# In the double slabs of a decoder step: DVE's work in another order, the forms' sums on DVE, the products in another order

**Profile.** How to read it: one execution, slowest core, us unless ns; L and a number is a source line. 1 busy time by engine, 2 the same in 40 slices (tenths; PEclk the granted TensorE clock), 3 DMA queues, 4 the chain that set the end, 5 groups by cost and what they waited for, 6 DMA issues and landing times.

```text
span 1286.9 us, 23663 instructions
## 1 busy us (share of the span) xinstructions
PE 1231.6 (96%) x9878; PEld 1189.2 (92%) x9878; DVE 884.5 (69%) x1519; ACT 465.3 (36%) x578; POOL 241.3 (19%) x325
## 2 busy tenths in 40 slices
PE   5999998899999999999989899999999999999897
PEld 5979995578999999999989899999999999999897
DVE  5468897776365688566678864556666966656985
ACT  5242336652243234233233453334323432222432
POOL 1101002135223222122220220033222302122100
PEclk9999999999999999999989999999999999999997
DMA  6573312023043213323212332122322132321131
GB/s 222 166 126 134 130 34 81 1 88 114 1 154 99 84 49 135 110 85 99 83 66 73 104 132 99 66 98 67 115 92 89 66 132 83 99 83 66 66 105 67
DMA packets 36432, 121.05 MB, mean 94 GB/s; under 512 B 8968, under 2 KB 10312, under 8 KB 31976
## 3 DMA queue, kind: packets, MB, share of 16 engines
q1 hardware_dynamic: 31576, 107.68, 25.7%
q0 software_dynamic: 2048, 10.54, 2.4%
q10 hardware_dynamic: 2704, 1.35, 0.4%
HBM read 115.94 MB, written 3.61 MB: 93 GB/s over the span
## 4 chain that ended last, share of the span: by engine, by line
PE 79%; DVE 12%; issue 5%; ACT 2%; POOL 1%; DMA 0%; DVEq 0%; SPq 0%; ACTq 0%; POOLq 0%
PE ps L1546 12%; PE ps L1547 12%; PE ps L1549 12%; PE ps L1226 4%; PE ps L1571 4%; PE ps L1572 4%; PE ps L1573 4%; PE ps L1229 4%; PE ps L1227 3%; PE ps L1093 2%; PE ps L1094 2%; PE ps L1096 2%; DVE ul L2153 2%; PE ps L1498 2%; PE ps L1175 2%
## 5 line engine op out<-in xcount | busy, mean ns | idle before, releaser
L1546 PE MATMUL ps<-xh,uh 128*128 128x260 f32 x1408 | 368.5, 283 | 0.0
L1547 PE MATMUL ps<-xl,uh 128*128 128x260 f32 x1408 | 367.8, 283 | 0.0
L1549 PE MATMUL ps<-xh,ul 128*128 128x260 f32 x1408 | 282.7, 282 | 0.0
L1546 PEld LDWEIGHTS ps<-xh,uh 128*128 128x128 f32 x1408 | 265.6, 189 | 0.1
L1547 PEld LDWEIGHTS ps<-xl,uh 128*128 128x128 f32 x1408 | 265.0, 188 | 0.1
L893 ACT ACTIVATE uh<-rawb 128x1024 fp32r<-128x1024 f32 (+1 forms) x148 | 151.5, 1029 | 245.2 <-PE ps L1549 148.6
L1549 PEld LDWEIGHTS ps<-xh,ul 128*128 128x128 f32 x1408 | 216.8, 188 | 0.0
L2153 DVE TENSOR_TENSOR ul<-rawb,uh 128x1024 fp32r<-128x1024 f32 (+1 forms) x148 | 176.2, 1194 | 58.5 <-ACT uh L893 58.2
L1571 PE MATMUL ps<-h_ring,uh 128*128 128x260 f32 x560 | 161.5, 288 | 15.0 <-DVE res L2240 15.0
L1572 PE MATMUL ps<-h_ring,uh 128*128 128x260 f32 x560 | 160.5, 287 | 0.0
L1573 PE MATMUL ps<-h_ring,ul 128*128 128x260 f32 x560 | 160.3, 286 | 0.0
(11 more groups left out here) (360 smaller groups left out, 2242.9 us busy)
## 6 DMA issues: line engine op xcount, KB each, us to landing
rawb<-in_wblocks SPq DMA_DIRECT2D x120, 512.0 KB, 3.5
w_raw<-in_wstream SPq DMA_DIRECT2D x26, 1024.0 KB, 5.1
rawb<-in_wblocks SPq DMA_DIRECT2D x16, 384.0 KB, 3.6
res<-in_x_t SPq DMA_DIRECT2D x4, 520.0 KB, 7.8
out_y<-yt SPq DMA_DIRECT2D x8, 260.0 KB, 2.2
tab<-bias_by_distance SPq DMA_DIRECT2D x16, 128.0 KB
wor<-in_wstream SPq DMA_DIRECT2D x4, 512.0 KB, 5.8
wm<-in_sgu_w ACTq DMA_DIRECT2D x1, 512.0 KB, 3.4
```

Source lines behind the costliest of these rows:

```text
L1546: pe.matmul(out[h], wh, xh[:, k, cols], start=(k == 0), stop=False)
L1547: pe.matmul(out[h], wh, xl[:, k, cols], start=False, stop=False)
L1549: ins = pe.matmul(out[h], wl, xh[:, k, h * HT:(h + 1) * HT], start=False, stop=(k == 7))
```

**Old kernel.**

- time, median of 3 runs: 1288.14 us (1287.69 to 1289.79)
- time of the profiled execution: 1288.63 us
- its span: 1286.9 us
- TensorE busy: 1231.6 us (96%), mean granted clock 0.985
- DVE busy: 884.5 us (69%)
- ACT busy: 465.3 us (36%)
- GpSimd (POOL) busy: 241.3 us (19%)

**Task.**

```python
D_MODEL = 1024; D_FF = 2816; FFN_CONV = 3

def causal_dwconv(x, buf, w, b):
    width = w.shape[0]
    t = x.shape[1]
    full = jnp.concatenate([buf.astype(x.dtype), x], axis=1)
    y = b
    for j in range(width):
        y = y + w[j] * full[:, j:j + t]
    return y, full[:, t:]

def conv_ffn(hn, buf, w_up, cw, cb, w_down):
    g, u = split_cols(hn @ w_up, (D_FF, D_FF))
    gc, new_buf = causal_dwconv(g, buf, cw, cb)
    return (jax.nn.gelu(gc) * u) @ w_down, new_buf

def reference(...):
    for layer in range(DEPTH):
        ...
        out, buf = conv_ffn(rmsnorm(yp, norm_ffn[layer]), zeros, *fw)
        yp = yp + out
```

**Change tried.** In a down slab behind an up slab, DVE makes the next unit's low part first and then the up slab's work, in five pieces over the steps 0, 1, 3, 4 and 6 instead of three over 0, 2 and 5. The sums of forms move from GpSimd to DVE, in all slabs. The products come in the order P1, P2, Q5, P6, Q3, P7, Q4; banks and their waits stay as they are. ACT's steps and the waits that name a product by its place follow suit. At the end of layer 0, `fill_in_c(3)` moves from step 1 to step 3.

```diff
-PRODUCTS = ("P1", "P2", "P6", "Q5", "P7", "Q3", "Q4")
+PRODUCTS = ("P1", "P2", "Q5", "P6", "Q3", "P7", "Q4")
...
 ACT, ffn_step
-                if g is not None and j == (0 if kind == "up" else 1):
+                if g is not None and j == (0 if kind == "up" else 2):
                     act.wait_ge(conv_done, layer * NF + g + 1)
                     act.activation(t1[:], t1[:], ACT.Gelu_apprx_tanh).then_inc(gel_done, 1)
-                if g is not None and g % 2 and j == (1 if kind == "up" else 4):
+                if g is not None and g % 2 and j == (1 if kind == "up" else 5):
                     act.wait_ge(hf_sum, HF_SUM + (layer * NF + g + 1) // 2)
                     act.activation(h_forms(g // 2, 0), fs[:], ACT.Copy).then_inc(h_hi, 1)
...
 DVE: evacuate_up ends with the line below, the rest of it becomes convolve
                 tt(fs[:, 2 * r:2 * r + 2, :], u, halves(rstd[:]), ALU.mult).then_inc(ev_dve, 1)
+
+            def convolve(d):
+
+                kind, layer, f, _ = DS[d]
+                r, fg = f % 2, layer * NF + f
                 dve.wait_ge(ev_dve, EV_DVE + EV[d, "gate"])
                 dve.wait_ge(st_in, fg + 1)
...
+            def form_sums(layer, f):
+
+                dve.wait_ge(h_ready, layer * NF + f + 1)
+                ch.link(tt(fs[:, 4, :], fs[:, 1, :], fs[:, 3, :], ALU.subtract))
+                tt(fs[:, 1, :], fs[:, 0, :], fs[:, 1, :], ALU.subtract)
+                ch.link(tt(fs[:, 5, :], fs[:, 4, :], fs[:, 0, :], ALU.subtract))
+                tt(fs[:, 6, :], fs[:, 2, :], fs[:, 5, :], ALU.add).then_inc(hf_sum, 1)
...
 DVE, ffn_step
                         if g is not None:
                             evacuate_up(d - 1)
+                            convolve(d - 1)
                     if j == 1 and g is not None:
                         gated(d - 1)
-                elif g is not None:
+                        if g % 2:
+                            form_sums(layer, g)
+                for n in low_at(FIRST[d] + j):
+                    unit_low(n)
+                if kind == "down" and g is not None:
                     if j == 0:
                         evacuate_up(d - 1)
-                    if j == 2:
+                    if j == 1:
+                        convolve(d - 1)
+                    if j == 3:
                         gated(d - 1)
-                    if j == 5:
+                    if j == 4:
+                        form_sums(layer, g)
+                    if j == 6:
                         forms_low(layer, g // 2)
-                for n in low_at(FIRST[d] + j):
-                    unit_low(n)
                 if kind == "down":
                     add_product(d, j, name)
...
-                        if d == FFN_END[layer] and layer == 0 and j in (0, 1):
+                        if d == FFN_END[layer] and layer == 0 and j in (0, 1, 3):
                             dve.wait_ge(ev_dve, EV_DVE + EV[d - 1, "Q4"])
-                            fill_in_c(2 * j)
-                            fill_in_c(2 * j + 1)
+                            for i in {0: (0, 1), 1: (2,), 3: (3,)}[j]:
+                                fill_in_c(i)
...
 GpSimd
-            def form_sums(layer, f):
-
-                pool.wait_ge(h_ready, layer * NF + f + 1)
-                pch.link(pool.tensor_tensor(fs[:, 4, :], fs[:, 1, :], fs[:, 3, :], ALU.subtract))
...
-                if g is not None and g % 2:
-                    form_sums(layer, g)
```

More of the change, by code:

```diff
@@ L669, in _ @@
             load(S0["in_c"], 0)
-            sp.wait_ge(u_lo, U_LO + unit_of(FFN_END[0], "Q3") + 1)
+            sp.wait_ge(u_lo, U_LO + unit_of(FFN_END[0], "P7") + 1)
             load(S0["in_c"] + 1, 1)
@@ L951, in down_squares @@
                 d = FFN_END[layer] - 1 + g // 2
-                act.wait_ge(ev_dve, EV_DVE + EV[d, "Q4" if g % 2 else "Q3"])
+                act.wait_ge(ev_dve, EV_DVE + EV[d, "Q4" if g % 2 else "P7"])
+                if g == 0:
+                    act.wait_ge(gbuf_free, (layer + 1) * (NF + 2))
                 first = 4 * (g // 2) + 1 - g % 2
@@ L975, in ffn @@
                             if layer == 0 and j == 4:
-                                act.wait_ge(unit_mm, UNIT_MM + unit_of(d, "P7") + 1)
+                                act.wait_ge(unit_mm, UNIT_MM + unit_of(d, "Q3") + 1)
                                 split(S0["in_c"], 0)
@@ L2296, in ffn @@
                                 split(S0["in_c"], 0)
-                                dve.wait_ge(ev_dve, EV_DVE + EV[d, "Q3"])
+                                dve.wait_ge(ev_dve, EV_DVE + EV[d, "P7"])
                                 fill_in_c(4)
@@ L2576, in states_out @@
                 pool.tensor_copy(ost[:, f, 2:].rearrange("p (b c) -> p b c", c=2), triples(f)[:, :, 1:3]).then_inc(gbuf_free, 1)
-            def form_sums(layer, f):
-                pool.wait_ge(h_ready, layer * NF + f + 1)
-                pch.link(pool.tensor_tensor(fs[:, 4, :], fs[:, 1, :], fs[:, 3, :], ALU.subtract))
-                pool.tensor_tensor(fs[:, 1, :], fs[:, 0, :], fs[:, 1, :], ALU.subtract)
-                pch.link(pool.tensor_tensor(fs[:, 5, :], fs[:, 4, :], fs[:, 0, :], ALU.subtract))
-                pool.tensor_tensor(fs[:, 6, :], fs[:, 2, :], fs[:, 5, :], ALU.add).then_inc(hf_sum, 1)
             def ffn_step(d):
```

**After the run.** The kernel now needs 2.0% more time.

| | before | changed |
|---|---|---|
| time, median | 1288.29 us (1287.69 to 1289.79, 4 runs) | 1314.03 us (1311.68 to 1316.02, 4 runs) |
| ratio to before, 95% interval | | 1.0197 (1.0178 to 1.0216) |
| time of the profiled execution | 1288.63 us | 1314.01 us |
| its span | 1286.9 us | 1312.3 us |
| TensorE busy, mean granted clock | 1231.6 us, 0.985 | 1239.7 us, 0.979 |

The account below looks back on a forecast made before the run. TensorE was taken to bound the kernel. Stops of 30 us in both layers against 15 us of waits removed gave +15 us, low clock perhaps 4 us more: 1306 us predicted, range 1291 to 1318 us.

Parts of the forecast that it names:

- 15 us of added waits: In the double slabs of both layers: 30 us of new stops against 15 us of waits removed, +15 us.
- 4 us of low clock: After long stops in double slabs: four of over 4 us instead of two of 3.9 us add perhaps 4 us.
- the forecast's reason: In double slabs Q4 follows P7, whose banks it needs, directly, so it stops until DVE has read P7.
- 2.7 us where narrow products come ahead of a sum of weight blocks: Stop before Q4 once per layer, read off DVE's sixth read in the old trace: about 2.7 us.
- 1.4 us where wide products come ahead of narrow sums: Stop once per layer where wide products precede narrow weight sums: 1.4 us.
- 1.0 us where no sums are in the way: Stop twice per layer with no sums in the way, one read and two handovers: 1.0 us each.
- the slabs behind an up slab: Stop before Q4, twice per layer: 4.9 us from the old trace, about half a microsecond less, 4.4 us.
- 3.4 us of low clock: After the longest old stop the granted clock averages 0.76 over 14 us, about 3.4 us more, in both layers.
- at most some 22 us to regain: Old waits in double slabs, 15.0 us, and the low clock after the longest, in both layers: at most some 22 us.
- The strongest way to the other side: DVE reaches P7's read at once everywhere: twelve stops of 1.0 us against 22 us regained, 1278 us; faster given 0.09.

**Why the prediction was right.**

The forecast was 1306 us, slower, with a range of 1291 to 1318 us; the kernel took 1314.03 us, 1.0197 of before. Its terms were 15 us of added waits and 4 us of low clock, which with 1288.1 us make 1307 us, 1 us more than it stated. The waits grew by 19.1 us and the slower matmuls took 8.1 us. Both terms were too small, so no error made up for another.

- **Main cause.** A double slab computes seven products of weight sums and sums of h. The new order puts Q4 directly behind P7. Q4 accumulates on P7's PSUM banks, so TensorE stands still until DVE has added P7 to `res`. That was the forecast's reason, and it holds: with the old order put back and the rest of the change kept, the kernel took 1279.64 us, so the order costs 34.4 us; the order alone, in the kernel before, took 1327.03 us, 38.7 us more than before. TensorE's waits for these additions went from 15.0 us to 34.1 us, and 32.4 us of that are the twelve stops before Q4.
- **The stops without an up slab's work, term by term.** Products are narrow in the last two slabs of a layer (three pairs of blocks instead of four). The forecast took 2.7 us where narrow products come ahead of a sum of weight blocks, from the place of DVE's sixth addition in the old trace: 2.65 us in both layers. It took 1.4 us where wide products come ahead of narrow sums: 1.47 and 1.19 us. It took 1.0 us where no sums are in the way: 0.88 us, four times. In these slabs an addition kept its place in DVE's queue, whichever product it belonged to, and so the old trace could tell the new stop.
- **The step that was mis-sized: the slabs behind an up slab.** These are the double slabs in which DVE still has the work of an up-projection slab to finish. The forecast took 4.4 us; they measured 5.10 to 5.58 us. It read the stop off the old trace (4.9 us) and took off half a microsecond for the forms' sums, which there replace the forms' low part. In the old trace DVE had begun the next slab's first low part at 673.59 us, within 0.1 us of the end of ACT's high part. In the changed kernel DVE was still gating and adding a product when ACT ended, and began 1.1 us late in all four slabs (in that of the 5.58 us stop ACT ended at 674.61 + 1.06 = 675.67 us and DVE began at 676.76 us). There a wait of 0.60 us for a weight block came on top. The forms' sums took 682.46 - 680.86 = 1.6 us in place of the 2.05 us of the forms' low part, as assumed. Twelve stops came to 32.4 us instead of 30, and one of 1.63 us in the last slab of layer 0 wasn't forecast: there, ahead of P6's addition, DVE waits 0.79 us for GpSimd before it scales a tile, and that instruction and the next take 1.45 and 2.06 us where the same two had just taken 0.48 and 0.95 us.
- **The clock.** The forecast gave 4 us for the low clock, because four long stops would replace two. TensorE's busy time rose by 5.4 us in the double slabs, not far from it; the other 2.7 us of the 8.1 us lie outside them, where TensorE's work is the same in both kernels, and no run shows why. The count was one short on both sides: before, the stop of 2.86 us brought the low clock as well, and in the changed kernel one of 2.65 us in layer 1 did (4 us at 0.58), so five places replaced three. The forecast also took 3.4 us of low clock for the old stop of 3.9 us in each layer. Its stretch of 14 us had a mean clock of 0.76 in layer 0, but that of layer 1 (1199 to 1213 us) had 0.88, 1.7 us. With the old order put back no stop was over 1.85 us, the clock stayed at 1.00 in all double slabs, and the busy time was 1227.4 us, 4.2 us below before: part of what the kernel before lost was clock as well.
- **What the change does bring.** The forecast had at most some 22 us to regain from the old stops, and the low part first and the work in pieces were to remove most of it. With the old order put back, these, the forms' sums on DVE and the move of `fill_in_c(3)` take 8.7 us off the time (1288.31 to 1279.64 us), well under half of that. The two stops of 3.9 us before P6 are gone, and the one of 2.86 us before P7 is down to 0.40 us. But in the four slabs behind an up slab Q4 now waits 1.47 to 1.85 us, where it had waited 0.22 us at most, so the waits fall only from 15.0 to 11.0 us: part of DVE's backlog moved to a later product. The sums on DVE cost nothing where TensorE sets the pace: in an undisturbed stretch of 110 us over up slabs TensorE is busy for all 110 us with them and without. How the 8.7 us divide between the parts wasn't tried.
- **The strongest way to the other side didn't come.** It ended at 1278 us and had DVE reaching P7's addition at once everywhere, with stops of 1.0 us. Only four of twelve stops were that short. Moving P7's addition ahead of the next low part and weight sum took the kernel from 1314.03 to 1296.85 us and the waits from 34.1 to 22.3 us: DVE's queue, in program order, is what makes the stop long.

The Trainium skill, "Perfetto Trace Analysis", section Matmuls, advises to rotate independent matmul groups through PSUM banks, so that the evacuation of one overlaps the matmuls of the next. The runs agree in the sense that another product between P7 and Q4 covers the addition (0.33 us of stop instead of 2.65 us); the groups here aren't independent, so the order of products has to do what the rotation would.

**What to carry to other kernels.**

Where a product accumulates on banks that another engine must read first, count the products between the two: one product of cover (here 2.9 us in the wide slabs) was worth more than everything else in the change. A new order that gives one dependence more distance can take it from another, so list all of them, P7 to Q4 as well as P1 to P6, before judging. And look at what stands in the reading engine's queue ahead of the read: the stop is that queue, not the 0.7 us of the read.

**What the hardware showed that was not expected.**

The low clock came after shorter stops too: with P7's addition ahead of the low part, stops of 3.01 to 3.07 us were each followed by a first matmul of 0.56 us, as those of 5 us were, and the 4 us around and behind each had a mean granted clock of 0.57 or 0.58. Equal stops don't always end alike: of the two of 2.65 us in the changed kernel, the one at 728.59 was followed by a stretch (728 to 744 us) at 1.00, the one at 1273.59 by this stretch (busy time, columns as above):

```profile
1274.00:1278.00 4.00, 4.00 (x23) 4.00 (x22) 0.76 (x2) 0.39 (x1) 0.00 (x0) 0.58 0.00 0
```

So a stop can cost more than its length, by an amount that can't be read from the length alone: in the double slabs the change added 19.1 us of waits and 5.4 us of slower matmuls. Nor does the first matmul tell it: behind the stop of 3.95 us in the kernel before it took 0.36 us, and 4 us at 0.57 followed. The Trainium skill, "TensorE: Matmul & The Clock Gate", section "Loop structure matters more than you think", says of DVE's copy out of PSUM that it "doesn't break PE warmth", in a loop whose next matmuls follow immediately. Here TensorE had none to issue until DVE had read, and after stops of 5.1 to 5.6 us the clock went to 0.50, the 1.2 GHz level: these traces show another case than the page's, and don't contradict it.
